# Dense projections of a two-layer hybrid attention kernel: fp32 products against three fp32r products of rounded parts and rests

**Profiler page.** One profiled execution on the slowest core, in us unless ns is written; L12 is line 12 of the kernel. 1 busy time (PEld: TensorE's weight loads), 2 busy tenths in 40 slices (PEclk: granted clock), 3 DMA queues, 4 the chain that ended last, 5 costly groups with the idle time before them and its releaser, 6 DMA issues.

```text
span 1794.7 us, 23037 instructions
## 1 busy us (share of the span) xinstructions
PE 1728.4 (96%) x8548; PEld 1381.3 (77%) x8548; DVE 1061.3 (59%) x1257; ACT 808.0 (45%) x868; POOL 179.8 (10%) x237
## 2 busy tenths in 40 slices
PE   7999999999999999999999899999999999999997
PEld 4567677779999856767776678888888888888884
DVE  2243332546654214342262588888888888888887
ACT  2023331133434103232113366777777777776764
POOL 2323002200000241100220100000000000000020
PEclk9999999999999999998999699999999999999999
DMA  9448333264545673413328399999999999999993
GB/s 246 132 157 256 97 95 94 86 203 142 183 140 171 144 200 108 140 48 96 93 84 281 136 365 357 402 360 394 362 388 356 397 355 400 349 403 356 391 393 114
DMA packets 230151, 424.91 MB, mean 237 GB/s; under 512 B 32414, under 2 KB 127934, under 8 KB 229884
## 3 DMA queue, kind: packets, MB, share of 16 engines
q1 hardware_dynamic: 217244, 383.62, 61.4%
q0 software_dynamic: 12832, 40.28, 7.1%
HBM read 403.70 MB, written 24.29 MB: 238 GB/s over the span
## 4 chain that ended last, share of the span: by engine, by line
PE 89%; DVE 6%; DMA 2%; ACT 2%; issue 1%; DVEq 0%; SPq 0%; ACTq 0%
PE ps L720 85%; PE ps L724 4%; DVE weights_low L1745 2%; DMA weights_in<-in_moe_w 2%; DVE arena L1745 2%; ACT weights_high L1363 2%; DVE arena L1945 1%; DMA arena<-in_vecs 0%; DVEq L2336 0%; DVE arena L2444 0%; ACT arena L1363 0%; DVE arena L1872 0%; DVE arena L2240 0%; DVE arena L1853 0%; ACT arena L1360 0%
## 5 line engine op out<-in xcount | busy, mean ns | idle before, releaser
L720 PE MATMUL ps<-arena 128*128 128x288 f32 (+20 forms) x3180 | 711.7, 381 | 29.4 <-DMA arena<-in_vecs 8.7
L720 PEld LDWEIGHTS ps<-arena 128*128 128x128 f32 (+7 forms) x3180 | 503.9, 181 | 217.9 <-issue 82.1
L1745 DVE TENSOR_TENSOR weights_low<-weights_in,weights_high 128x3072 fp32r<-128x3072 f32 (+1 forms) x192 | 589.3, 3088 | 105.2 <-ACT weights_high L1363 105.0
L1363 ACT ACTIVATE weights_high<-weights_in 128x3072 fp32r<-128x3072 f32 (+1 forms) x192 | 489.6, 2560 | 196.1 <-PE ps L720 169.3
L720 PE MATMUL ps<-weights_high,item_high 128*128 128x512 f32 x704 | 278.0, 395 | 7.1 <-DVE weights_low L1745 6.4
L720 PE MATMUL ps<-weights_high,item_low 128*128 128x512 f32 x704 | 274.6, 390 | 0.0
L720 PE MATMUL ps<-weights_low,item_high 128*128 128x512 f32 x704 | 274.4, 390 | 0.0
L1360 ACT ACTIVATE arena<-arena 128x128 f32<-128x128 f32 (+12 forms) x191 | 75.5, 410 | 248.6 <-DVE arena L1745 82.0
L720 PEld LDWEIGHTS ps<-weights_high,item_high 128*128 128x128 f32 x704 | 132.6, 188 | 36.0 <-DVE weights_low L1745 8.8
L720 PEld LDWEIGHTS ps<-weights_high,item_low 128*128 128x128 f32 x704 | 132.4, 188 | 28.0
L720 PEld LDWEIGHTS ps<-weights_low,item_high 128*128 128x128 f32 x704 | 132.7, 188 | 26.4
(11 more groups left out here) (189 smaller groups left out, 1467.3 us busy)
## 6 DMA issues: line engine op xcount, KB each, us to landing
weights_in<-in_moe_w SPq DMA_DIRECT2D x192, 768.0 KB, 8.4
weights_in<-in_moe_w SPq DMA_DIRECT2D x48, 1536.0 KB, 9.9
weights_in<-in_moe_w SPq DMA_DIRECT2D x64, 512.0 KB, 5.2
ffn_in<-in_ffn_w SPq DMA_DIRECT2D x30, 1024.0 KB, 7.1
weights_in<-in_moe_w SPq DMA_DIRECT2D x16, 1024.0 KB, 9.0
arena<-in_w_in SPq DMA_DIRECT2D x32, 384.0 KB, 4.0
arena<-in_w_in SPq DMA_DIRECT2D x32, 256.0 KB, 4.9
token_slots<-arena SPq DMA_DIRECT2D x12, 512.0 KB, 7.2
```

The source lines that it names most:

```text
L720: return nc.tensor.matmul(out, lhsT, rhs, start=start, stop=stop)
L1363: return nc.scalar.activation(out, x, ACT.Copy, scale=scale)
L1745: return V.tensor_tensor(out, x, y, op)
```

**Old kernel.**

- median of 3 runs: 1798.84 us (1789.1 to 1800.04)
- the profiled execution, its own time: 1797.12 us
- its span: 1794.7 us
- mean granted TensorE clock: 0.979 of full speed
- PE (TensorE matmul) busy: 1728.4 us, 96%
- DVE (VectorE) busy: 1061.3 us, 59%
- ACT (ScalarE) busy: 808.0 us, 45%
- DMA: 424.91 MB, mean 237 GB/s

**Computes.**

```python
def mixer(h, prm, past):
    (q, kc, vc, ks, vs, kw, vw, g_nsa, u, o_pre, if_pre, g_a, g_b) = split_cols(h @ prm['w_in'])
    ...
    o_cmp, o_sel = nsa_core(q, kc_all, vc_all, ks_all, vs_all, ...)
    ...
    o_m, (c_new, n_new, m_new), conv_new = mlstm_branch(u, o_pre, if_pre, ...)
    merged = jax.nn.sigmoid(g_a) * (o_nsa @ w_up_a) + jax.nn.sigmoid(g_b) * (o_m @ w_up_b)
    return merged @ w_out, ...

for l in range(2):
    x = x + mixer(rmsnorm(x, norm_mix[l]), ...)
    x = x + channel_mixer(rmsnorm(x, norm_ffn[l]), l, ...)     # l = 0: dense, l = 1: 8 experts, top 2
y = rmsnorm(x, norm_final)
```

**Change tried.** Keys, values, `u` and `o_pre` of both layers go through `triple`. ScalarE makes rounded copies of the 8 tiles of `hT` (`mTh`) and of the weights, in 8 pieces for each layer (4 of 1584 elements for each partition for keys and values, 4 of 2048 for `u` and `o_pre`); VectorE makes the rests (`mTl`, and `dense_low`, which is written over the raw weights). Two buffers hold the rounded pieces, so piece i + 2 is rounded once TensorE has used piece i. Keys and values are taken in two halves over k: the first four k of all three row tiles, then the last four. q and the 36 gate columns stay fp32.

```diff
@@ buffers
+        wif = take(288, ring0 + SLOT + 4096).rearrange("p (k n) -> p k n", k=KD)
+        mraw = [alias(f"dense_in_{i}", 4096, ring0 + i * SLOT, F32) for i in range(3)]
+        mlow = [alias(f"dense_low_{i}", 4096, ring0 + i * SLOT) for i in range(3)]
+        mhigh = [alias(f"dense_high_{i}", 2048, Y_at + 2048 * i) for i in range(2)]
+        mTh, mTl = (... 8 tiles of 288 each, at Z_at and at B_at ...)
@@ SyncE: when the slots are loaded again
-                freed = {3: (q_pe, 4), 4: (kv_pe, 3), 5: (kv_pe, 6), 6: (u_pe, 4)}
+                freed = {3: (q_pe, 4), 4: (kv_pe, 4), 5: (kv_pe, 8), 6: (u_pe, 4)}
@@ TensorE
+            def triple(o, wh, wlo, xh, xl, first, last):
+                mm(o, wh, xh, first, False)
+                mm(o, wh, xl, False, False)
+                return mm(o, wlo, xh, False, last)
...
                 for f in range(2):
-                    pe.wait_ge(wl[(1 + f) % 3].sem, mixer_in(l, 1 + f))
-                    w = pslot(1 + f, KD, KV_HALF)
-                    for m in range(3):
...
-                            i = mm(ps[0:ROWS[m], b, 0:KV_HALF], hT[:, k, m * P:m * P + ROWS[m]], w[:, k, :], k == 0, k == KD - 1)
-                        i.then_inc(kv_pe.sem, 1)
+                    for part in range(2):
+                        i = 2 * f + part
+                        pe.wait_ge(wlo_ev.sem, wlo_ev.at(l, i + 1))
+                        wh, wlo = dense_high(i), dense_low(i)
+                        for m in range(3):
...
+                            for k in range(4):
+                                kk = 4 * part + k
+                                if f == 0 and m == 0:
+                                    pe.wait_ge(dl_ev.sem, dl_ev.at(l, kk + 1))
+                                x = triple(ps[0:ROWS[m], b, 0:KV_HALF], mTh[kk][:, r], mTl[kk][:, r], wh[:, k, :], wlo[:, k, :],
+                                           kk == 0, kk == KD - 1)
+                            if part == 1 or m == 2:
+                                x.then_inc(kv_pe.sem, 1)
...
                 for h in range(MH):
...
+                    pe.wait_ge(wlo_ev.sem, wlo_ev.at(l, 5 + h // 2))
+                    wh, wlo = (t[:, :, (h % 2) * P:(h % 2) * P + P] for t in (dense_high(4 + h // 2), dense_low(4 + h // 2)))
                     for k in range(KD):
-                        m = mm(ps[:, 2 + h, 0:N], w[:, k, h * P:h * P + P], hT[:, k, :], k == 0, k == KD - 1)
+                        m = triple(ps[:, 2 + h, 0:N], wh[:, k, :], wlo[:, k, :], mTh[k], mTl[k], k == 0, k == KD - 1)
                     m.then_inc(u_pe.sem, 1)
...
@@ ScalarE, in norm
+                for k in range(KD):
+                    act.wait_ge(h_ev.sem, h_ev.at(idx, k + 1))
+                    copy(mTh[k], hT[:, k, :]).then_inc(dh_ev.sem, 1)
+                    if k == 3:
+                        dense_rounded(l, 0)
+                dense_rounded(l, 1)
...
+            def dense_rounded(l, i):
+                act.wait_ge(wl[(1, 2, 0, 1)[i // 2]].sem, mixer_in(l, 1 + i // 2))
+                if i >= 2:
+                    event, n = ((kv_pe, 1), (kv_pe, 4), (kv_pe, 5), (kv_pe, 8), (u_pe, 2), (u_pe, 4))[i - 2]
+                    act.wait_ge(event.sem, event.at(l, n))
+                copy(dense_high(i), dense_raw(i)).then_inc(wh_ev.sem, 1)
@@ ScalarE, behind norm
+                for i in range(2, 6):
+                    dense_rounded(l, i)
                 act.wait_ge(kv_ev.sem, kv_ev.at(l))
...
+                for i in range(6, 8):
+                    dense_rounded(l, i)
@@ VectorE, in norm
                 for k in range(KD):
                     V.scalar_tensor_tensor(out=hT[:, k, :], ...).then_inc(h_ev.sem, 1)
+                    if k >= 1:
+                        dense_rows_low(l, k - 1)
+                    if k == 4:
+                        dense_rest(l, 0)
+                dense_rows_low(l, KD - 1)
+                dense_rest(l, 1)
...
+            def dense_rows_low(l, k):
+                dve.wait_ge(dh_ev.sem, dh_ev.at(l, k + 1))
+                tt(mTl[k], hT[:, k, :], mTh[k].bitcast(F32), ALU.subtract).then_inc(dl_ev.sem, 1)
+
+            def dense_rest(l, i):
+                dve.wait_ge(wh_ev.sem, wh_ev.at(l, i + 1))
+                tt(dense_low(i), dense_raw(i), dense_high(i).bitcast(F32), ALU.subtract).then_inc(wlo_ev.sem, 1)
@@ VectorE, behind norm
                 for f in range(2):
+                    dense_rest(l, 2 + 2 * f)
                     for m in range(3):
...
+                    dense_rest(l, 3 + 2 * f)
                 for h in range(MH):
...
+                    if h == 1:
+                        dense_rest(l, 6)
...
+                dense_rest(l, 7)
```

More of the change, by code:

```diff
@@ L326, in build, with alias, dense_piece, dense_raw @@
         Wh = [whs[:, i * UW:i * UW + UW] for i in range(3)]
+        def alias(name, n, at, dtype=F32R):
+            return nc.alloc_sbuf_tensor_at(name, [P, n], dtype, offset=BASE + 4 * at)
+        mraw = [alias(f"dense_in_{i}", 4096, ring0 + i * SLOT, F32) for i in range(3)]
+        mlow = [alias(f"dense_low_{i}", 4096, ring0 + i * SLOT) for i in range(3)]
+        mhigh = [alias(f"dense_high_{i}", 2048, Y_at + 2048 * i) for i in range(2)]
+        mTh, mTl = ([t[:, i, :] for j in range(2) for t in (alias(f"dense_rows_{n}_{j}", 4 * N, at + 4 * N * j)[:, :].rearrange(
+            "p (k n) -> p k n", k=4),) for i in range(4)] for n, at in (("high", Z_at), ("low", B_at)))
+        def dense_piece(i, t):
+            if i < 4:
+                return t[:, 0:KD * KV_HALF].rearrange("p (k n) -> p k n", k=KD)[:, 4 * (i % 2):4 * (i % 2) + 4, :]
+            return t.rearrange("p (k n) -> p k n", k=KD)[:, :, 256 * (i % 2):256 * (i % 2) + 256]
+        def dense_raw(i):
+            return dense_piece(i, mraw[(1, 2, 0, 1)[i // 2]][:, :])
+        def dense_low(i):
+            return dense_piece(i, mlow[(1, 2, 0, 1)[i // 2]][:, :])
+        def dense_high(i):
+            if i < 4:
+                return mhigh[i % 2][:, 0:4 * KV_HALF].rearrange("p (k n) -> p k n", k=4)
+            return mhigh[i % 2][:, :].rearrange("p (k n) -> p k n", k=KD)
         yg = [t.rearrange("p k n -> p (k n)")[:, 0:2 * D].rearrange("p (r c) -> p r c", r=2) for t in (hT, xT, hT)]
@@ L404, in build @@
         cvp_in, cmp_in = ev("conv_in", 16), ev("cmp_in", 16 * 34)
-        q_pe, cv_pe, kv_pe, u_pe, o_pe, if_pe, ct_pe, kt_pe, hid_pe, mqk_pe, kc_pe = ev("mixer_tensor", 41).steps(
-            4, 1, 6, 4, 4, 1, 9, 1, 2, 8, 1)
+        q_pe, cv_pe, kv_pe, u_pe, o_pe, if_pe, ct_pe, kt_pe, hid_pe, mqk_pe, kc_pe = ev("mixer_tensor", 43).steps(
+            4, 1, 8, 4, 4, 1, 9, 1, 2, 8, 1)
         xg_ev, q_ev, kv_ev, u_ev, cst_ev, uc_d, if_ev, qz_ev = ev("mixer_vector", 26).steps(8, 4, 6, 4, 1, 1, 1, 1)
@@ L410, in build @@
         lf_d, ct_d, lf_d2, row_d, c_ev, mqk_ev, hidr_ev, kc_d = ev("compress_vector", 19).steps(1, 4, 1, 1, 2, 8, 1, 1)
+        dh_ev, dl_ev = ev("dense_rows_high_ev", KD), ev("dense_rows_low_ev", KD)
+        wh_ev, wlo_ev = ev("dense_weights_high", 8), ev("dense_weights_low", 8)
         cs_pe, cx_d, cx_a, cx_n, cx_t, pct_ev = (ev("cs_pe", 2), ev("cx_sub", 2), ev("cx_exp", 2), ev("cx_norm", 2),
@@ L570, in mixer_chunk @@
                     elif j == 4:
-                        m = pslot(s, KD, 548)
-                        put(s, split(m[:, :, 0:n], w[:, :, o:o + n], (0, 4, 8)))
-                        put(s, [(m[:, :, n:548], w[:, :, OFF_IF + MH:OFF_IF + 2 * MH])])
+                        put(s, [(mraw[s][:, :].rearrange("p (k n) -> p k n", k=KD), w[:, :, o:o + 512])])
+                        put(s, [(wif[:, :, 0:32], w[:, :, OFF_IF:OFF_IF + 32]),
+                                (wif[:, :, 32:36], w[:, :, OFF_IF + MH:OFF_IF + 2 * MH])])
                     else:
-                        put(s, split(pslot(s, KD, n), w[:, :, o:o + n], (0, 3, 6, 8)))
+                        put(s, split(mraw[s][:, 0:KD * n].rearrange("p (k n) -> p k n", k=KD), w[:, :, o:o + n], (0, 3, 6, 8)))
                 elif j == 5:
@@ L794, in _ @@
                 for f in range(2):
-                    pe.wait_ge(wl[(1 + f) % 3].sem, mixer_in(l, 1 + f))
-                    w = pslot(1 + f, KD, KV_HALF)
-                    for m in range(3):
[L798 to L805, removed]
-                            i = mm(ps[0:ROWS[m], b, 0:KV_HALF], hT[:, k, m * P:m * P + ROWS[m]], w[:, k, :], k == 0, k == KD - 1)
-                        i.then_inc(kv_pe.sem, 1)
-                pe.wait_ge(wl[0].sem, mixer_in(l, 3))
-                w = pslot(0, KD, 512)
+                    for part in range(2):
[3 more added lines that the diff above has]
+                        for m in range(3):
+                            b = (4 + 3 * f + m) % 8
+                            r = slice(m * P, m * P + ROWS[m])
+                            if part == 0 and b < 2:
+                                pe.wait_ge(q_ev.sem, q_ev.at(l, b + 1))
+                            elif part == 0 and b == 7:
```

(26 more changed lines are left out.)

**Estimate beforehand.** TensorE alone was taken to set the pace of the changed stretch. Savings of 6.1 and 7.1 us a layer, 26.4 us in both, less 1 to 2 us for waits and the delayed convolution, gave 1774 us, range 1765 to 1786.

**After the run.** New time over old: 0.9879, so faster.

| | before | after |
|---|---|---|
| median | 1796.42 us (4 runs, 1789.1 to 1800.04) | 1770.97 us (4 runs, 1767.29 to 1774.62) |
| ratio to the kernel before | | 0.9879, 95% interval 0.9855 to 0.9904 |
| span of the profiled execution | 1794.7 us | 1765.7 us |
| mean granted TensorE clock in it | 0.979 | 0.982 |
| PE busy | 1728.4 us | 1699.4 us |

A forecast was written before the change was run, and what follows sets the result against it.

The forecast's parts named there:

- Two records for one fp32 matmul: Layer 0's keys, values, u, o_pre and gates: 240 records are 120 fp32 matmuls, so 0.667 us (396 columns) or 0.491 us (288).
- The gain per product: Three fp32r products against one fp32: 0.096 us saved on u and o_pre, 0.147 us on keys and values; 13.2 us a layer.
- The line between 288 and 512 columns: Estimate of one fp32r product of 396 columns, 0.173 us, between the SwiGLU's 0.132 us and the experts' 0.218 us.
- Small waits: Allowance of 1 to 2 us for small waits and the delayed convolution, set against the saving.
- The strongest way to the other side: Margins fail at most of 16 weight pieces, 2 to 3 us each; some 45 us waits, about 1818 us; slower by over 1%: 0.03.
- these margins: Later weight pieces: 4 to 4.5 us of ScalarE and VectorE work fits within a piece's 6.3 us, about 2 us to spare.
- That the gain reaches the end: Stages behind the changed one are unchanged and start earlier, so the saving of 26.4 us in both layers should reach the end.

**Why the prediction was right.**

The time was forecast at 1774 us (1765 to 1786) and came out at 1770.97 us, with 25.4 us gained where 24.8 were forecast.

**The main cause.** TensorE paces the stage of keys, values, `u` and `o_pre`, and three fp32r products keep it busy for less time than one fp32 product: 0.543 us against 0.678 for 396 columns (48 in a layer), and 0.401 us against 0.488 for 288 columns (64 in a layer). Measured as wholes, keys and values fell from 32.55 to 26.06 us and `u` and `o_pre` from 31.24 to 25.69, together 12.04 us a layer, and the chain of waits shows the stage falling from 67.80 to 55.76 us in one layer and to 55.78 in the other. With all of the preparation kept and only the products turned back to fp32 the kernel took 1797.8 us, 0.15% over the kernel before with an interval that includes no difference, and the stage 68.43 us. So the pace of the products is the cause, and nothing else in the change gains anything. At the full clock of 2.4 GHz one cycle for each column is 0.165 us for 396 columns and 0.120 us for 288, and one fp32 product takes four times this and a little: 0.665 us, while the weights stay 128 columns wide or 32, is 4 x 0.166, and 0.485 is 4 x 0.121. The Trainium skill, "FP8 and Floating Point Precision", section "TensorE Precision Notes", says that true fp32 takes four passes through the array; the trace agrees with 4 x 0.166 and 4 x 0.121 us. If an fp32r product were one such pass, three would take three quarters of the time; the trace shows 0.80 (396 columns) and 0.82 (288) of it, since an fp32r product costs 0.180 and 0.133 us and not 0.166 and 0.121.

**Two records for one fp32 matmul.** The profile shows the fp32 stage as 240 records, and the forecast counted them as 120 matmuls. That was the reading that decided the sign: taken as one matmul a record, 0.2455 us for an fp32 matmul of 288 columns would have faced 0.40 us for three products, and the forecast would have been a loss.

**The gain per product was sized a little too high.** The forecast took, for three products against one of fp32, 0.395 against 0.491 us (288 columns) and 0.520 against 0.667 (396), and so 13.2 us a layer; measured were 0.401 against 0.488, 0.543 against 0.678, and 12.04. Three of its four numbers came from counts that are off at their edges. The SwiGLU's 0.132 us is 20.00 us over 152 records, but records that hang over the edges of the window are counted too, and the distance is 0.133. The 0.2455 us is 19.64 us over 80 records, but the last record lies in it with its whole duration, 0.41 us, and the distance is 0.2425. The 0.218 us for 512 columns is 99.15 us over 454 records, of which 34 are transposes of 128 columns; in a stretch of wide products alone the distance is 10.9 us / 48 = 0.227 us (first and last start of every third record, experts, before the change):

```profile
L720 PEld LDWEIGHTS ps<-weights_high,item_low x17: 187/188/188, 1300.0 to 1310.9; 128*128 128x128 f32 x17
```

The line between 288 and 512 columns was sound: drawn between 0.133 and 0.227 it gives 0.179 us for 396, against 0.180 measured, where the forecast got 0.173 from its two low ends. What the fp32 products of keys and values cost at each change between weights of 128 and of 32 columns (0.678 against 0.665 us in the mean) was not in the forecast and worked in its favour.

**Small waits were allowed for, and none came.** The forecast took off 1 to 2 us for waits of TensorE on the preparation; the profile shows none in either layer. The preparation came much as worked out: the first piece of weights was ready 6.45 us after the rows were begun (forecast 6.5), the second 12.2 us after (forecast 12.65), and every piece of `u` and `o_pre` about 1.8 us ahead of need (forecast 2). The two small errors cancel, and that they do is luck: 26.4 less 1.6 was forecast, 24.06 less nothing is in the chains.

**The strongest way to the other side** was that these margins fail at most pieces and the kernel ends near 1818 us. They hold, but they are real and not wide. With each piece of weights rounded twice, which adds 1.5 to 1.9 us to a piece, the stage grew by 0.7 us only; with each rounded three times, TensorE waited 7.1 us in layer 0's stage, the stage took 64.4 us, and the kernel took 1788.4 us, so that two thirds of the gain were gone (17.4 of 25.4 us).

**That the gain reaches the end** was argued from unchanged stages behind. The first wide product of the experts' stage, after all of layer 1's mixer, began at 1012.8 us before and at 983.1 us after. That is 29.7 us earlier, 24.06 of it from the two stages. Of the other 5.6 us, 6.3 came between the end of layer 1's stage and this product (less 0.7 lost earlier), in step with the clock, which was granted at 0.91 there before and at 0.93 after. Over 23 runs of the kernel before, a mean clock higher by 0.001 went with 1.72 us less time. With each run's time multiplied by its clock the two kernels lie 23.2 us apart, 1759.6 against 1736.4, so some 2 of the 25.4 us of the medians may be the clock's and not the change's. That 24.8 us forecast meet 25.4 measured so closely is in part chance: against the median of the 23 other runs of the kernel before, 1791.99 us, the gain is 21.0 us.

**What to carry to other kernels.**

Where TensorE paces an fp32 stage, as here with 288 and 396 columns, splitting operands into a rounded part and a rest for three fp32r products was worth 18 to 20% of the products' time, if the rounding and the subtraction fit into the time that one weight piece keeps TensorE busy; here 4.2 us of them against 6.4. The three products leave out rest times rest; what that does to the result was not measured here. Work out the turnaround of a buffer (used, rounded, rest, used again) against the length of a piece, since its margin, and not the engines' busy share, says whether the gain is kept. Take the distance of pipelined matmuls from first and last starts, not from a count in a window or from the mean duration, and find out first how many records one matmul makes.

**What was not expected of the hardware.**

- An fp32r product costs more than its columns. At the full clock of 2.4 GHz 288 columns are 0.120 us, 396 are 0.165 us and 512 are 0.213 us; the distances were 0.133, 0.180 and 0.227 us, 13 to 15 ns more in all three. One record of an fp32 matmul, at two cycles for each column, is 0.240 and 0.330 us for 288 and 396 columns, and its distances were 0.2425 and 0.3325 us, 2.5 ns more in both. The first is (30.02 - 0.19) / 123, from the loads of weights for `u` and `o_pre` before the change, which follow each other without a pause:

```profile
87.93 30.02 PEld L720 LDWEIGHTS ps<-arena 128*128 128x128 f32 x124
```

  The Trainium skill, "TensorE: Matmul & The Clock Gate", section "Wait — 56ns, not 53.3ns?", gives N / 2.4 GHz plus about 2.5 ns for back-to-back matmuls. With two cycles for a column the fp32 records agree with it (2.5 ns); the fp32r products do not (13 to 15 ns), and the measurement decides here.
- The 13 to 15 ns don't come from the length of the weight load. The third row tile, the 32 sample rows, has weights of 32 columns, which load in 0.11 us and not in 0.19, and its products of 396 columns follow each other in the same 0.18 us (layer 0, start, length, engine, what):

```profile
59.73 0.11 PEld L753 LDWEIGHTS ps<-dense_high,dense_rows_high 128*32 128x32 f32 x1
...
59.91 0.11 PEld L753 LDWEIGHTS ps<-dense_low,dense_rows_high 128*32 128x32 f32 x1
...
60.08 0.11 PEld L753 LDWEIGHTS ps<-dense_high,dense_rows_low 128*32 128x32 f32 x1
```

  What they do come from stays open.
- Runs of one kernel on one core scatter with the granted clock: with fp32 products and the preparation kept, 1787.38 us at 0.985 and 1813.24 us at 0.971.
